# Differential attention: the second key chunk's maps are combined on GpSimd, and the first chunk is turned and applied first

## The chip, the cores and the metric

The kernel runs on the eight cores of one Trainium2 chip, each with its own 256 of the 2048 query rows. The metric is the device time in microseconds of the slowest core. Engines are named as in the profile: PE is TensorE, DVE is VectorE, ACT is ScalarE, POOL is GpSimd, SP issues transfers.

## The reference

One layer of a decoder: RMSNorm and a combined projection, then two kinds of attention side by side, the output projection, a gated feed-forward block and a last norm. The change touches only the differential attention, four heads with two score maps each:

```
sc = jnp.einsum('bqhd,bkhd->bhqk', qb, k) * scale
sc = jnp.where(causal, sc, -jnp.inf)
p = jax.nn.softmax(sc, axis=-1).reshape(b, DIFF_HEADS, 2, Q_BLOCK, s)
a = p[:, :, 0] - lam * p[:, :, 1]
return jnp.einsum('bhqk,bkhd->bqhd', a, v)
```

The other eight heads are stick-breaking attention: a product of sigmoids running backwards over the keys takes the place of softmax.

## The kernel before, in words

Every core owns two tiles of 128 query rows, t = 1 and t = 0. Keys come in two chunks of 1024, c = 0 and c = 1; tile 1 needs both, tile 0 only chunk 0. The attention runs through eight pairs g. Pairs 0 to 3 are stick-breaking heads, two to a pair; pairs 4 to 7 are the four differential heads, whose two maps are m = 0 and 1. A pair has six score steps: four for tile 1 (maps 0 and 1, each chunk 1 and then chunk 0) and two for tile 0. The function attention_plan writes down at which step ("time") each engine handles which piece, and every engine walks through that list by itself in the order given by events; semaphores hold the engines together.

A differential step goes like this. TensorE makes 128x1024 scores in one of two PSUM buffers (score, L993). VectorE takes their negated row maximum (maximum, L1171 for the chunk with the diagonal, L1173 otherwise), and for tile 1 the minimum of the two chunks' results (L1180, one column wide). ScalarE writes the exponentials to SBUF with their row sums (exponential, L1081), both chunks only when the pair of maxima is complete. The next scores wait until the buffer's exponentials are made.

When a tile's exponentials are all there, weigh (L1191 to L1194) makes the sums, their inverse and one ratio per row, which holds minus lambda; combine (L1200) adds the second map, times that ratio, to the first, in SBUF. TensorE turns the result in eight 128x128 transposes (turn, L1025), ScalarE copies it from PSUM (L1089), and TensorE multiplies it with the values (apply, L1040). ScalarE's finish (L1098, L1104) takes the output out with its sum of squares, GpSimd makes the power of -1/2 (rstd, L1274 and L1275), VectorE the norm (L1214), TensorE turns the result (lay, L1048), ScalarE and VectorE split it into a high and a low part (L1110 and mix_lo, L1220).

In between, VectorE also makes the low part of the chunks of w_out that are loaded ahead (out_lo, L1396). In pair 5's place it stands right behind the combine. In the stick-breaking pairs GpSimd makes differences of 1024 columns (L1265) behind VectorE's scans (L1161).

For tile 1 the two combines stand two steps apart in the plan: the first with the weigh, the second two steps later (one for the last pair), behind the maxima of the next pair's first two steps. The turns follow the same order, chunk 1 and then chunk 0.

Of the kernel before, what the change touches and what calls it, by code (L numbers as in the profile page):

```python
# [11 lines left out]
ALU = mybir.AluOpType  # L12
# [772 lines left out]
def attention_plan():  # L785

    steps, turns, plan = [], [], {}
    when = lambda time, what, entry: plan.setdefault(time, {}).setdefault(what, []).append(entry)
    for g in range(PAIRS):
        stick = g < STICKS
        for t in (1, 0):
            n = 2 * g + 1 - t
            first_step = len(steps)
            for m in range(2):
                for c in ((1, 0) if t else (0,)):
                    i = len(steps)  # L800
                    step = dict(i=i, g=g, t=t, m=m, c=c, n=n, stick=stick, diag=c == t, opens=c == t, closes=c == 0,
                                unit=2 * n + m, use=n - 2 * STICKS)
                    steps.append(step)
                    when(i, "score", step)
                    if stick:
                        turn = dict(step, u=len(turns), closes_out=m == 1 and c == 0)
                        turns.append(turn)

                        late = max(0, i + 2 - 6 * STICKS)
                        when(i + 3 + (late == 1), "turn", turn)  # L810
                        when(i + 4 + (1 + late if i + 2 >= 6 * STICKS else 0), "apply", turn)
            last = len(steps) - 1
            if not stick:
                when(last + 2, "weigh", dict(n=n, t=t, use=n - 2 * STICKS, through=last + 1))
                if g == PAIRS - 1:

                    turned_at = [last + 3, last + 4] if t else [last + 4]
                    applied_at = [time + 1 for time in turned_at]
                    combined_at = [last + 2, last + 3]
                else:  # L820

                    turned_at = [last + 4, last + 6] if t else [last + 6]
                    combined_at = [last + 2, last + 4] if t else [last + 4]
                    applied_at = [time + (1 if g == PAIRS - 2 and t == 0 else 2) for time in turned_at]
                for k, c in enumerate((1, 0) if t else (0,)):
                    turn = dict(g=g, t=t, c=c, n=n, m=0, stick=False, use=n - 2 * STICKS, u=len(turns), opens=c == t,
                                closes=c == 0, closes_out=c == 0)
                    turns.append(turn)
                    when(combined_at[k], "combine", turn)
                    when(turned_at[k], "turn", turn)  # L830
                    when(applied_at[k], "apply", turn)
            done = max(time for time, what in plan.items() if "apply" in what)
            when(done + 1, "finish", dict(n=n, g=g, t=t, stick=stick, use=n - 2 * STICKS, turns=len(turns)))
            when(done + 2, "norm", dict(n=n, g=g, t=t, stick=stick))
            if t == 0:
                when(done + 3, "lay", dict(g=g))
                when(done + 4, "low", dict(g=g))
    return steps, turns, plan
# [8 lines left out]
def set_of(use):  # L847

    return use % SETS if use else SETS
# [19 lines left out]
def attention_programs(nc, ctx, C, D, M, base):  # L869
# [35 lines left out]
    lambdas, lam_prod, junk = M["lambdas"], M["lam_prod"], M["junk"]  # L905
    z, turn_bank, o_bank = C["wide"], C["turn"], C["out_bank"]

    names = ["scored", "gated", "scanned", "differed", "ends_set", "maxed", "bounded", "exped", "weighed", "combined",
             "turned", "evacuated", "applied", "o_copied", "squared", "normed", "mixed", "laid", "mix_hi", "mix_lo",
             "lam_loaded", "lam_ready", "g_loaded", "dve_step", "pool_step"]  # L910
    S = {n: sem(n) for n in names}
# [97 lines left out]
    def tensor(pe):  # L1009
        def turn(u):  # L1010
            if u["stick"]:
                pe.wait_ge(S["differed"], u["u"] + 1)
                source = attn[u["u"] % ATTN_RING]
            else:
                pe.wait_ge(S["combined"], u["u"] - FIRST_DIFF + 1)
                source = probs[set_of(u["use"])][:, u["c"], :]
            for half in range(2):
                if u["u"] == 0:

                    pe.wait_ge(C["v_copied"], V_TILES)  # L1020
                else:
                    pe.wait_ge(S["evacuated"], 2 * u["u"] - 1 + half)
                for j in range(4):
                    k = 4 * half + j
                    mm = pe.transpose(turn_bank[half][:, j * P:(j + 1) * P], source[:, k * P:(k + 1) * P], C["ident"][:])  # L1025
                mm.then_inc(S["turned"], 1)

        def apply(u):
            g, n = u["g"], u["n"]
            pe.wait_ge(v_loaded[g % V_RING], 16 * (g // V_RING + 1))  # L1030
            if u["opens"] and n >= 2:
                pe.wait_ge(S["o_copied"], n - 1)
                if n % 2 and n >= 3:
                    pe.wait_ge(S["mix_lo"], (n - 3) // 2 + 1)
            cols = slice(u["m"] * HEAD_DIM, (u["m"] + 1) * HEAD_DIM) if u["stick"] else slice(0, COLS)
            for half in range(2):
                pe.wait_ge(S["evacuated"], 2 * u["u"] + half + 1)
                for j in range(4):
                    k = 4 * half + j
                    mm = pe.matmul(o_bank[n % 2][:, cols], attn_t[2 * (u["u"] % 2) + half][:, j * P:(j + 1) * P],  # L1040
                                   v_sb[g % V_RING][:, u["c"] * CHUNK_TILES + k, cols], start=u["opens"] and k == 0,
                                   stop=u["closes"] and k == CHUNK_TILES - 1)
            mm.then_inc(S["applied"], 1)

        def lay(e):
            pe.wait_ge(S["mixed"], 2 * e["g"] + 2)
            for t in range(TILES):
                mm = pe.transpose(o_bank[1][:, (2 + t) * P:(3 + t) * P], mix[e["g"] % 2][:, t, :], C["ident"][:])  # L1048
            mm.then_inc(S["laid"], 1)

        for time in range(LAST_TIME + 1):
            for what, entry in events(time):
                if what == "score":
                    if entry["i"] >= EARLY_STEPS:
                        score(pe, entry)
                elif what == "turn":
                    turn(entry)
                elif what == "apply":
                    apply(entry)
                elif what == "lay":  # L1060
                    lay(entry)
            M["tensor_ahead"](pe, time)
# [68 lines left out]
    def vector(dve):  # L1131
# [50 lines left out]
        def weigh(e):  # L1182
            held = set_of(e["use"])
            dve.wait_ge(S["exped"], e["through"] - FIRST_DIFF)
            if e["use"] >= SETS:

                dve.wait_ge(S["o_copied"], e["n"] - SETS + 1)
            sums = row_sum[held]
            parts = sums[:, 0:4:2]
            if e["t"]:  # L1190
                chain(dve.tensor_tensor(total[held], sums[:, 0:4:2], sums[:, 1:4:2], ALU.add))  # L1191
                parts = total[held]
            chain(dve.reciprocal(inverse[held], parts))
            chain(dve.scalar_tensor_tensor(out=ratio[held], in0=parts[:, 0:1], scalar=neg_lam, in1=inverse[held][:, 1:2],  # L1194
                                           op0=ALU.mult, op1=ALU.mult))

        def combine(u):
            held = set_of(u["use"])
            first, second = probs[held][:, u["c"], :], probs[held][:, 2 + u["c"], :]
            dve.scalar_tensor_tensor(out=first, in0=second, scalar=ratio[held], in1=first, op0=ALU.mult, op1=ALU.add)\  # L1200
               .then_inc(S["combined"], 1)

# [20 lines left out]
        for time in range(LAST_TIME + 1):  # L1223
# [12 lines left out]
            for what, entry in events(time):  # L1236
                if what == "score":
                    (scan if entry["stick"] else maximum)(entry)
                elif what == "weigh":
                    weigh(entry)  # L1240
                elif what == "combine":
                    combine(entry)
                elif what == "norm":
                    norm(entry)
                elif what == "low":
                    low_mix(entry)
            M["vector_ahead"](dve, time)

    def gpsimd(pool):
# [18 lines left out]
        def rstd(e):  # L1268
# [5 lines left out]
            chain(pool.tensor_scalar(var[n % 4][:, used], sum_sq[n % 4][:, used], 1.0 / width, EPS, ALU.mult, ALU.add))  # L1274
            pool.tensor_tensor(var[n % 4][:, used], var[n % 4][:, used], C["exponent"][:, used], ALU.pow).then_inc(S["normed"], 1)  # L1275

        for time in range(LAST_TIME + 1):
            for what, entry in events(time):
                if what == "score" and entry["stick"]:
                    differ(entry)  # L1280
                elif what == "finish":
                    rstd(entry)

# [468 lines left out]
```

## Time and profile before

| what | value |
|---|---|
| median of three runs | 805.27 us (788.17 to 878.97) |
| profiled execution, its own time | 787.97 us |
| its span, slowest core (core 0) | 786.1 us |
| spans of all cores | 777.8 to 786.1 us |
| busy: TensorE, weight load, VectorE, ScalarE, GpSimd | 749.6, 656.9, 429.3, 325.6, 143.1 us |

The profile is one execution. The trace shows when each instruction ran, and for an engine that sat idle, what ended the idle time. The differential pairs run from about 490 to 575 us of the span.

### The profile page before, as it was taken

The page shows a single profiled execution, that of the slowest core. Times are in us where ns is not written, and L with a number is a line of the kernel's source. Part 1 is how long each engine was busy: PE and PEld are TensorE (multiplying, and loading weights), DVE is VectorE, ACT ScalarE, POOL GpSimd, SP SyncE. Part 2 cuts the span into 40 slices and gives each one's busy share as a digit, 9 for nine tenths or more (in the row PEclk, how much of TensorE's full clock was granted, in tenths as well). Part 3 has the DMA queues.
Part 4 walks back from the last instruction along what each step waited for, and adds up shares of the span by engine and source line. Part 5 has one row for each costly group of instructions (what it writes and reads, how often), then busy time and mean ns, then how long its engine had stood idle before and what let it go on. Part 6 is the DMA issues. An engine that isn't in the chain of part 4 may idle for free.

```text
span 786.1 us, 11349 instructions; the slowest of 8 cores (777.8 to 786.1 us)
## 1 busy us (share of the span) xinstructions
PE 749.6 (95%) x4384; PEld 656.9 (84%) x4384; DVE 429.3 (55%) x584; ACT 325.6 (41%) x569; POOL 143.1 (18%) x130
## 2 busy tenths in 40 slices
PE   3999989999999999999999999899999999999997
PEld 2878878888888888888879888788988999999995
DVE  4688685456765000200047887788466556656653
ACT  4556364111122211311236666677555345335433
POOL 1255530233311000000026565000112000000000
PEclk9999999999999999999999999999999999999999
DMA  6536567334364611139956887584343655555521
GB/s 194 165 118 216 178 214 242 118 107 141 120 209 132 240 65 41 54 97 237 269 178 137 188 202 181 140 206 184 108 162 109 200 200 162 190 204 169 185 85 53
DMA packets 65765, 125.77 MB, mean 160 GB/s; under 512 B 6928, under 2 KB 27152, under 8 KB 65584
## 3 DMA queue, kind: packets, MB, share of 16 engines
q1 hardware_dynamic: 63568, 123.50, 52.4%
q10 hardware_dynamic: 2048, 1.41, 0.8%
q8 instruction: 35, 0.57, 0.3%
q14 instruction: 18, 0.15, 0.1%
q0 software_dynamic: 96, 0.14, 0.1%
HBM read 95.24 MB, written 28.61 MB: 158 GB/s over the span
## 4 chain that ended last, share of the span: by engine, by line
PE 66%; DVE 7%; issue 3%; POOL 3%; ACT 3%; DMA 2%; ACTq 0%; POOLq 0%; DVEq 0%
PE out L741 10%; PE turn L741 10%; PE wide L703 8%; PE out L1640 8%; PE turn L1640 8%; PE wide L1415 8%; PE out L703 3%; PE wide L993 3%; PE out L1040 3%; PE wide L741 3%; POOL a_attn L1265 2%; DVE wide L1171 2%; DVE a_product L1161 1%; DMA p_wraw<-in_w_qk 1%; PE wide L1424 1%
## 5 line engine op out<-in xcount | busy, mean ns | idle before, releaser
L703 PE MATMUL wide<-p_hhi,p_whi 128*128 128x512 f32 x184 | 74.9, 407 | 13.3 <-DVE p_wlo L548 9.5
L1449 DVE TENSOR_TENSOR f_wlo<-f_wraw,f_whi 128x1024 fp32r<-128x1024 f32 x66 | 77.3, 1219 | 11.1 <-ACT f_whi L1445 11.1
L1040 PEld LDWEIGHTS out<-a_v,a_attnt 128*128 128x128 f32 x576 | 69.7, 192 | 6.0 <-issue 3.4
L703 PE MATMUL wide<-p_hhi,p_wlo 128*128 128x512 f32 x184 | 73.3, 398 | 0.0
L703 PE MATMUL wide<-p_hlo,p_whi 128*128 128x512 f32 x184 | 73.1, 398 | 0.0
L1040 PE MATMUL out<-a_v,a_attnt 128*128 128x64 f32 (+1 forms) x576 | 69.3, 273 | 2.2 <-DVE mix_lo L1220 2.0
L1445 ACT ACTIVATE f_whi<-f_wraw 128x1024 fp32r<-128x1024 f32 x66 | 65.1, 1045 | 0.0
L453 ACT ACTIVATE p_out<-p_raw 128x512 fp32r<-128x512 f32 (+1 forms) x40 | 23.1, 582 | 93.1 <-DVE p_raw L600 85.6
L993 PE MATMUL wide<-a_k,a_q 128*128 128x512 f32 x192 | 56.4, 419 | 5.2 <-ACT a_probs L1081 4.4
L703 PEld LDWEIGHTS wide<-p_hhi,p_whi 128*128 128x128 f32 x184 | 35.4, 193 | 22.4 <-DVE p_wlo L548 9.5
L1089 ACT ACTIVATE a_attnt<-turn 128x512 f32<-128x512 f32 x72 | 39.1, 597 | 33.1 <-PE turn L1025 33.1
L1640 PE MATMUL turn<-f_h2hi,f_whi 128*128 128x256 f32 x176 | 50.0, 284 | 0.3 <-DVE f_h2lo L1530 0.3
L1640 PE MATMUL out<-f_h2hi,f_whi 128*128 128x256 f32 x176 | 49.9, 283 | 0.0
L1640 PE MATMUL out<-f_h2lo,f_whi 128*128 128x256 f32 x176 | 49.8, 283 | 0.0
L1640 PE MATMUL out<-f_h2hi,f_wlo 128*128 128x256 f32 x176 | 49.8, 283 | 0.0
L1640 PE MATMUL turn<-f_h2lo,f_whi 128*128 128x256 f32 x176 | 49.8, 283 | 0.0
L1640 PE MATMUL turn<-f_h2hi,f_wlo 128*128 128x256 f32 x176 | 49.8, 283 | 0.0
L1265 POOL TENSOR_TENSOR a_attn<-a_product 128x1024 f32<-128x1024 f32 x22 | 41.6, 1891 | 30.1 <-DVE a_product L1161 30.1
L993 PEld LDWEIGHTS wide<-a_k,a_q 128*128 128x128 f32 x192 | 33.5, 192 | 14.2 <-issue 9.5
L741 PE MATMUL turn<-p_vhi,p_hhi 128*128 128x512 f32 x112 | 43.6, 389 | 0.0
L741 PE MATMUL turn<-p_vhi,p_hlo 128*128 128x512 f32 x112 | 43.6, 389 | 0.0
L741 PE MATMUL turn<-p_vlo,p_hhi 128*128 128x512 f32 x112 | 43.6, 389 | 0.0
(198 smaller groups left out, 1837.3 us busy)
## 6 DMA issues: line engine op xcount, KB each, us to landing
k_scratch<-p_out SPq DMA_DIRECT2D x32, 512.0 KB, 3.6
a_k<-k_scratch SPq DMA_DIRECT2D x32, 512.0 KB, 10.0
f_wraw<-in_w_gate SPq DMA_DIRECT2D x22, 512.0 KB, 3.4
f_wraw<-in_w_up SPq DMA_DIRECT2D x22, 512.0 KB, 4.9
f_wraw<-in_w_down SPq DMA_DIRECT2D x22, 512.0 KB, 4.9
p_wraw<-in_w_qk SPq DMA_DIRECT2D x36, 256.0 KB, 5.0
p_xraw<-in_x_all SPq DMA_DIRECT2D x16, 512.0 KB, 4.7
v_scratch<-p_vout SPq DMA_DIRECT2D x32, 256.0 KB, 2.0
```

The lines of the kernel that those rows point to most:

```text
L453: act.activation(out_hi[o % OUTS][:, 0:w], raw[o % 2][:, 0:w], ACT.Copy).then_inc(out_hi_made, 1)
L703: mm = pe.matmul(bank[o % BANKS][:, 0:w], w_part[s][:, c, :], h_part[:, c, :], start=(c == 0 and i == 0), stop=(c == KC - 1 and i == 2))
L741: mm = pe.matmul(v_bank_of(m)[:], h_part[b][:, c, cols], w_part[c][:], start=(c == 0 and i == 0), stop=(c == KC - 1 and i == 2))
L993: mm = pe.matmul(out, query, keys, start=part == 0, stop=part == 1)
L1040: mm = pe.matmul(o_bank[n % 2][:, cols], attn_t[2 * (u["u"] % 2) + half][:, j * P:(j + 1) * P], v_sb[g % V_RING][:, u["c"] * CHUNK_TILES + ...
L1089: act.activation(attn_t[2 * (u["u"] % 2) + half][:], turn_bank[half][:], ACT.Copy).then_inc(S["evacuated"], 1)
L1171: found = dve.tensor_tensor_reduce(held_z, held_z, C["causal"][:], -1.0, 3e38, ALU.add, ALU.min, into)
L1265: pool.tensor_tensor(attn[i % ATTN_RING][:], held[:, at_col + 1:at_col + CHUNK + 1], held[:, at_col:at_col + CHUNK], ALU.subtract)\
L1415: mm = pe.matmul(z[t][:, cols], left, right[:, cols], start=False, stop=last and i == 2)
L1445: eng.activation(w_hi[q % RING][:], w_raw[q % RING][:], ACT.Copy).then_inc(S["w_hi"], 1)
L1449: dve.tensor_tensor(w_lo[q % RING][:], w_raw[q % RING][:], w_hi[q % RING][:].bitcast(F32), ALU.subtract).then_inc(S["w_lo"], 1)
L1640: mm = pe.matmul(into, w[slot][:, chunk], h[:, c, :], start=(c == 0 and i == 0), stop=(c == KC - 1 and i == 2))
```

## The change

For tile 1 the chunks are turned and applied in the order 0, 1. Both combines are planned at the time of the weigh. VectorE combines chunk 0 in one operation as before; GpSimd combines chunk 1, in a tensor_scalar that multiplies the second map by the ratio and a tensor_tensor that adds it to the first. Both wait for a new semaphore, "weighed", that the ratio increments; TensorE's turn of chunk 1 waits for another, "pooled". For tile 0 the sums are first copied to a tile of their own. GpSimd walks its list in the order of the plan, so that the new combine stands ahead of the rstd of the tiles finished later.

```diff
-                for k, c in enumerate((1, 0) if t else (0,)):
-                    turn = dict(g=g, t=t, c=c, n=n, m=0, stick=False, use=n - 2 * STICKS, u=len(turns), opens=c == t,
-                                closes=c == 0, closes_out=c == 0)
+                for k, c in enumerate((0, 1) if t else (0,)):
+                    turn = dict(g=g, t=t, c=c, n=n, m=0, stick=False, use=n - 2 * STICKS, u=len(turns), opens=c == 0,
+                                closes=c == t, closes_out=c == t)
                     turns.append(turn)
-                    when(combined_at[k], "combine", turn)
+                    when(combined_at[0], "combine", turn)
...
-                pe.wait_ge(S["combined"], u["u"] - FIRST_DIFF + 1)
+                if u["c"]:
+                    pe.wait_ge(S["pooled"], u["use"] // 2 + 1)
+                else:
+                    pe.wait_ge(S["combined"], u["use"] + 1)
...
-            parts = sums[:, 0:4:2]
             if e["t"]:
                 chain(dve.tensor_tensor(total[held], sums[:, 0:4:2], sums[:, 1:4:2], ALU.add))
-                parts = total[held]
-            chain(dve.reciprocal(inverse[held], parts))
-            chain(dve.scalar_tensor_tensor(out=ratio[held], in0=parts[:, 0:1], scalar=neg_lam, in1=inverse[held][:, 1:2],
-                                           op0=ALU.mult, op1=ALU.mult))
+            else:
+                chain(dve.tensor_copy(total[held], sums[:, 0:4:2]))
+            chain(dve.reciprocal(inverse[held], total[held]))
+            dve.scalar_tensor_tensor(out=ratio[held], in0=total[held][:, 0:1], scalar=neg_lam, in1=inverse[held][:, 1:2],
+                                     op0=ALU.mult, op1=ALU.mult).then_inc(S["weighed"], 1)
...
+            dve.wait_ge(S["weighed"], u["use"] + 1)
             dve.scalar_tensor_tensor(out=first, in0=second, scalar=ratio[held], in1=first, op0=ALU.mult, op1=ALU.add)\
...
-                elif what == "combine":
+                elif what == "combine" and entry["c"] == 0:
                     combine(entry)
...
+        def combine(u):
+            held = set_of(u["use"])
+            first, second = probs[held][:, u["c"], :], probs[held][:, 2 + u["c"], :]
+            pool.wait_ge(S["weighed"], u["use"] + 1)
+            chain(pool.tensor_scalar(second, second, ratio[held], None, ALU.mult))
+            pool.tensor_tensor(first, first, second, ALU.add).then_inc(S["pooled"], 1)
```

## Rows read from the trace of the kernel before

**Rows 1.** Head of the page.

```profile
span 786.1 us, 11349 instructions; the slowest of 8 cores (777.8 to 786.1 us)
```

**Rows 2.** Busy us (x instructions) per engine, then clock, DMA: third differential head.

```profile
535.10:550.10 15.00, 14.35 (x100) 12.59 (x99) 12.86 (x23) 11.40 (x27) 1.47 (x4) 1.00 0.39 142
```

**Rows 3.** Waits, 503.5 to 550 us: who waited for whom, total us, times, longest.

```profile
ACT a_probs L1081 <- DVE small L1180: 9.9, 6, 2.8
```

**Rows 4.** Instructions in order (start, us), VectorE: ratios, minima, combine, w_out's low part.

```profile
503.54 0.22 DVE L1194 SCALAR_TENSOR_TENSOR small<-small 128x1 f32<-128x1 f32 x1
...
507.39 0.16 DVE L1180 TENSOR_TENSOR small<-small 128x1 f32<-128x1 f32 x1
...
519.49 0.22 DVE L1194 SCALAR_TENSOR_TENSOR small<-small 128x1 f32<-128x1 f32 x1
519.75 1.28 DVE L1200 SCALAR_TENSOR_TENSOR a_probs<-a_probs,small 128x1024 f32<-128x1024 f32 x1
520.95 1.22 DVE L1396 TENSOR_TENSOR f_olo<-f_oraw,f_ohi 128x1024 fp32r<-128x1024 f32 x1
...
524.48 0.16 DVE L1180 TENSOR_TENSOR small<-small 128x1 f32<-128x1 f32 x1
...
535.10 0.22 DVE L1194 SCALAR_TENSOR_TENSOR small<-small 128x1 f32<-128x1 f32 x1
...
539.49 0.16 DVE L1180 TENSOR_TENSOR small<-small 128x1 f32<-128x1 f32 x1
...
550.13 0.22 DVE L1194 SCALAR_TENSOR_TENSOR small<-small 128x1 f32<-128x1 f32 x1
```

**Rows 5.** Instructions in order, VectorE: idle time (in brackets) behind the second combine.

```profile
510.63 1.23 DVE L1171 CUSTOM_DVE_ANT_0 wide<-wide,causal 128x1024 f32<-128x1024 f32 x1 [1.03 <-PE wide L993]
...
527.21 1.23 DVE L1171 CUSTOM_DVE_ANT_0 wide<-wide,causal 128x1024 f32<-128x1024 f32 x1 [0.65 <-PE wide L993]
```

**Rows 6.** Instructions in order, GpSimd and VectorE side by side.

```profile
441.00 1.89 POOL L1265 TENSOR_TENSOR a_attn<-a_product 128x1024 f32<-128x1024 f32 x1
441.07 2.10 DVE L1214 SCALAR_TENSOR_TENSOR a_mix<-a_oraw,small,g_mix 128x64 f32<-128x64 f32 x2 [0.31 <-POOL small L1275]
...
445.65 2.35 DVE L1161 TENSOR_TENSOR_SCAN a_product<-wide,a_product,small 128x1024 f32<-128x1024 f32 x1 [0.29 <-ACT wide L999]
448.08 1.89 POOL L1265 TENSOR_TENSOR a_attn<-a_product 128x1024 f32<-128x1024 f32 x1 [0.75 <-DVE a_product L1161]
449.20 2.29 DVE L1161 TENSOR_TENSOR_SCAN a_product<-wide,strict 128x1024 f32<-128x1024 f32 x1 [0.88 <-ACT wide L999]
...
509.12 0.47 DVE L1214 SCALAR_TENSOR_TENSOR a_mix<-a_oraw,small,g_mix 128x64 f32<-128x64 f32 x2
```

**Rows 7.** Groups on GpSimd by shape: count, busy us, mean ns, idle before.

```profile
L1265 POOL TENSOR_TENSOR a_attn<-a_product 128x1024 f32<-128x1024 f32 x22 | 41.6, 1891 | 30.1 <-DVE a_product L1161 30.1
L1503 POOL TENSOR_TENSOR f_squaresum<-f_squaresum,f_square 128x512 f32<-128x512 f32 x2 | 2.6, 1287 | 0.9 <-ACT f_square L1460 0.8
L394 POOL MEMSET p_cos<- 128x2048 f32 x1 | 1.8, 1817 | 0.0
...
L360 POOL TENSOR_TENSOR p_squaresum<-p_square,p_square 128x256 f32<-128x256 f32 x1 | 0.7, 732 | 7.0 <-ACT p_square L420 7.0
```

**Rows 8.** Instructions in order, TensorE: idle times in brackets; the last pair's second turn.

```profile
508.93 1.66 PE L993 MATMUL wide<-a_k,a_q 128*128 128x512 f32 x4 [2.22 <-ACT a_probs L1081]
...
531.16 1.17 PE L993 MATMUL wide<-a_k,a_q 128*128 128x512 f32 x4 [0.22 <-ACT a_probs L1081]
...
552.26 2.02 PE L1040 MATMUL out<-a_v,a_attnt 128*128 128x128 f32 x16 [1.09 <-DVE mix_lo L1220]
...
559.64 1.04 PE L1025 MATMUL turn<-ident_sb,a_probs 128*128 128x128 f32 x8
```

**Rows 9.** As rows 2, one microsecond of the first head; clock is the third last.

```profile
510.00:511.00 1.00, 1.00 (x5) 0.80 (x4) 0.37 (x1) 0.86 (x2) 0.00 (x0) 0.50 1.07 203
```

**Rows 10.** Chain that ended last, in order of time (start, us).

```profile
573.25 5.14 DMA f_oraw<-in_w_out
```

More of the change, by code:

```diff
@@ L906, in attention_programs @@
     z, turn_bank, o_bank = C["wide"], C["turn"], C["out_bank"]
-    names = ["scored", "gated", "scanned", "differed", "ends_set", "maxed", "bounded", "exped", "weighed", "combined",
+    names = ["scored", "gated", "scanned", "differed", "ends_set", "maxed", "bounded", "exped", "weighed", "combined", "pooled",
              "turned", "evacuated", "applied", "o_copied", "squared", "normed", "mixed", "laid", "mix_hi", "mix_lo",
@@ L1280, in gpsimd @@
                     differ(entry)
+                elif what == "combine" and entry["c"]:
+                    combine(entry)
                 elif what == "finish":
```

## The prediction

> **What bounds the kernel now.** I read the head of the page first, for the span [rows 1], then the chain of waits and the busy times of the differential stage, the only one that the change touches. TensorE is busy 14.35 of 15.00 us in the third differential head and VectorE 12.86 [rows 2]; neither is full, so what counts is who waits. ScalarE waits 9.9 us in this stage for the last small operation of a pair of maxima (L1180) [rows 3], and TensorE up to 2.22 us at once for ScalarE's exponentials [rows 8]. So the bound is a loop: scores (TensorE), two maxima and the small minimum L1180 (VectorE), exponentials (ScalarE), next scores. With two score buffers a pair can't start before the last pair's exponentials free them. What is put on VectorE ahead of L1180 lengthens the loop; what stands behind it may hide.
>
> **The parts.** I give times from the end of the ratio (L1194 start plus 0.22 us), where the wait "weighed" is released: 503.76, 519.71, 535.32 and 550.35 us for pairs 4 to 7 [rows 4].
>
> Removed: four second combines on VectorE, 1.28 us each as the first one [rows 4]. In pairs 4 to 6 this one stands behind L1180, and after it VectorE still idles 1.03 and 0.65 us until new scores [rows 5]; the third case is the same by its place. Removing it lengthens that idle time: gain 0. Pair 7's stands behind mix_lo, for which TensorE waited [rows 8], and ahead of nothing that is late: 0. If the idle time were not there, the four would be worth 5.1 us.
>
> Turned order: the same eight transposes and sixteen products, other operands, and the same issue slots: 0. The first chunk's combine keeps the place of the old first one. The second chunk's turn is asked latest for pair 7, at 559.64 us, 9.3 us after the ratio [rows 8]: what hides GpSimd's pair from TensorE is 9.3 us long. The copy added for short tiles (four times, 128x2, 0.16 us like other small ones in [rows 4]) stands behind L1180, in the idle time: 0. No DMA is issued or moved.
>
> Added on GpSimd: per pair a tensor_scalar and an add over 128x1024. For the add two-operand rows give 0.73 us at 256 columns and 1.29 at 512, so 0.56 per 256 more, and 2.40 at 1024; the subtraction over 1024 took 1.89 [rows 7]. I take 2.40, since the 512 row is an in-place add as the new one; 1.89 is the low end. For the tensor_scalar there is no row of size. Bounds: half of a 2048-column memset, 0.91, and the add's 2.40 [rows 7]; I take 1.0, nearest to the memset, because it too streams one tensor. GpSimd follows a wait by 0.08 us (a scan ends at 445.65 + 2.35 = 448.00, GpSimd begins at 448.08 [rows 6]).
>
> The cost is not GpSimd's time but **what it locks out**. In the stick-breaking stage GpSimd ran from 441.00 to 442.89; two VectorE norms (64 columns, both tensors in SBUF), begun at 441.07, took 2.10 us, ending at 443.17, where two take 0.47 without GpSimd [rows 6]. A scan whose one operand is in PSUM began at 449.20, inside GpSimd's 448.08 to 449.97, and took its 2.29 [rows 6]. So VectorE waits for a whole GpSimd operation where both its operands lie in SBUF, and not otherwise. The Trainium skill ("SBUF — State Buffer", Who interferes with whom) states this as an exclusive lock held for the whole instruction, given to the one that starts first; the trace agrees in the direction in which GpSimd holds it. By the rows alone, the new pair locks out the combine, the w_out rest (L1396), the norm and the small L1180, all with two SBUF operands; the maxima read scores from PSUM and run on.
>
> Who starts first: VectorE's combine follows the ratio by 0.03 to 0.04 us [rows 4], GpSimd would by 0.08 [rows 6]. I take VectorE first. Then the combine ends at +1.32, tensor_scalar at +2.32, the add runs from +2.40 to +4.80. L1180 now starts at:
> - pair 4: 507.39, +3.63. It waits to +4.80: **1.17 us**.
> - pair 5: 524.48, +4.77. Ahead of it stands the w_out rest, 1.22 us [rows 4], which competes with GpSimd's pair. If it goes first (ends 522.17), tensor_scalar ends at 523.17, the add at 525.65; if second, it ends at 523.25 and the add at 525.65 too. L1180 waits from 524.48 to 525.65: **1.17 us**.
> - pair 6: 539.49, +4.17: **0.63 us**.
> - pair 7: no more maxima; mix_lo reads PSUM: 0.
>
> Each is on the loop in full: ScalarE waits for L1180, TensorE for ScalarE. Later, GpSimd's small rstd comes behind the add, at +4.8 instead of at once, and the norm with it by about a microsecond; it falls into the idle time that the removed combine widened to over 1.8 us: 0. **Sum: 1.17 + 1.17 + 0.63 = 3.0 us.** It reaches the end: the layer behind is in order on TensorE, and its one long transfer wait, 5.14 us for w_out at 573.25 [rows 10], begins when VectorE frees the buffer behind attention, so it moves along. The profiled execution took 787.97 us, 1.87 above its span [rows 1]. 787.97 + 3.0 = **791.0 us**. The median of the runs shown, 805.27, lies 17.3 above that execution.
>
> The Trainium skill ("GPSIMD Engine Reference", Performance versus the Vector engine) has 4.50 us for an add over 2048 columns; half, 2.25, is an estimate, and it would make the sum 2.5 instead of 3.0.
>
> Bounds of the sum by [rows 7]: low 0.91 and 1.89, the pair ends at +4.20, delays 0.57, 0.57 to 0.99, 0.03, sum 1.2; high 2.40 and 2.40, +6.20, delays 2.57, 2.6, 2.03, sum 7.2. The low 0 comes where L1180, one element wide, isn't locked out; a gain is excluded only as far as the idle time holds.
>
> **The rivals.**
> (a) *GpSimd starts first.* For: the margin is 0.05 us, and on pairs of norms GpSimd did win. Then tensor_scalar (+0.08 to +1.08) holds back the combine to +2.36, 1.04 late, and the add runs to +4.84. Pair 4: L1180 at +4.67 waits to +4.84, 1.2 late. Pair 5: the w_out rest waits behind the add, to +6.06 instead of +2.46, 3.6 late, or goes ahead of it, 1.2. Pair 6: 1.04. Pair 7: mix_lo 1.04 late, and TensorE waits for it (1.09 us already [rows 8]). Sum 4.5 to 6.9: 792.5 to 794.9 us. The Trainium skill's lock (the same section) goes to the earlier starter: by it this rival is exactly the case of a late VectorE.
> (b) *Nothing is locked out that matters*: one-element operations slip through, or the add is at its low end. No change: 788.0 to 789.2 us. Against it: 64 columns were locked out [rows 6].
> (c) *VectorE relieved*: were the removed combine on the loop, 3 x 1.2 less: 784.4 us. Against it the idle times [rows 5].
> (d) *Slower by over 2%, GpSimd becomes the bound.* If the tensor_scalar with a scalar per row is a slow one, every delay of L1180 grows with it, and past 9.3 us after the ratio TensorE's second turn waits too [rows 8]. 2% is 15.8 us, 12.8 above my sum, 4.3 for each of three pairs: it decides from +9.1 on, a tensor_scalar of 5.3 us. It would give 804 us and more. Against it: no plain operation over 1024 columns on GpSimd took over 1.89 us [rows 7].
> (e) *The clock falls more often.* At pair 4 TensorE idled 2.22 us [rows 8], and in the stretch behind it the granted clock was 0.50, the 1.2 GHz level [rows 9]; the score group took 1.66 us where another took 1.17 [rows 8], 0.5 more. Longer idle times in pairs 5 and 6 could do the same: two groups each, 1 to 2 us on top, 792 to 793 us. Against it: after 1.09 us idle [rows 8] it stayed up.
>
> **The numbers.** Chances: forecast 0.45, (a) 0.20, (b) 0.17, (c) 0.04, (d) 0.04, (e) 0.10. For the kernel itself the range is 787.5 (b) to 797.2 (the high price, 7.2, and 2 for the clock). But with no change in code the runs shown reach from 788.17 to a median of 805.27; a median of the new kernel may stand as high, 805.27 + 3.0, so the high end is 808. Of a measurement of this kernel 2% is about what can be told from no change. Faster by more: 0.01, only (c) with more than the trace holds. Slower by more: (d) and a little of (a) with (e), 0.05. Within: 0.94.
>
> **What would show it.** In the changed trace: GpSimd's tensor_scalar begins when the first combine ends, at about +1.3; the add takes 1.9 to 2.4 us; L1180 of pairs 4 to 6 starts or ends late, at the add's end; VectorE's idle time ahead of the next maximum grows by about 1.2 us; the second turn waits for nothing. Wrong, if the combine itself takes over 2 us (a), if L1180 stays at +3.6 to +4.8 (b), if the third head's stage is shorter than 15.0 us (c), or if the tensor_scalar takes over 3 us (d).

## The result

The changed kernel is slower, by little: three executions took 795.46, 796.94 and 798.47 us against 788.17 and 789.44 before, a ratio of 1.0107 with a 95% interval of 1.0087 to 1.0128, some 8.4 us. (Executions in which one die ran at a lower clock are left out, in this and in all comparisons below.) My 791.0 had the sign and not the size.

Nearly all of it arises in the differential stage. I measure that stage between the starts of the ratio (the scalar_tensor_tensor of weigh) of pairs 4 and 7, which stands in every kernel:

| kernel | pair 4 to 5 | 5 to 6 | 6 to 7 | sum |
|---|---|---|---|---|
| before, core 0 (all cores) | 15.95 (14.50 to 16.06) | 15.61 | 15.03 | 46.59 (45.15 to 46.70) |
| changed, core 0 (all cores) | 18.66 (17.54 to 18.66) | 16.79 | 18.28 | 53.73 (52.76 to 53.73) |

On core 0 the sum grew by 7.1 us, and the whole span by 6.8, from 786.1 to 792.9 us. The two profiled executions lie 7.5 us apart (787.97 and 795.46); the last microsecond of the 8.4 I have not placed.

The page of the changed kernel shows these groups on GpSimd (core 0; count, busy us, mean ns):

```profile
L1285 POOL TENSOR_SCALAR a_probs<-a_probs,small 128x1024 f32<-128x1024 f32 x4 | 16.8, 4196 | 30.9 <-DVE small L1197 30.9
L1286 POOL TENSOR_TENSOR a_probs<-a_probs 128x1024 f32<-128x1024 f32 x4 | 9.5, 2371 | 0.3
```

The add took 2.37 us, as estimated. The tensor_scalar is recorded with 4.20, which is not all its own. Pair 4 on core 0, instructions in order of time (start, us), VectorE and GpSimd:

```profile
504.09 0.22 DVE L1197 SCALAR_TENSOR_TENSOR small<-small 128x1 f32<-128x1 f32 x1
504.34 1.28 DVE L1204 SCALAR_TENSOR_TENSOR a_probs<-a_probs,small 128x1024 f32<-128x1024 f32 x1
504.41 3.94 POOL L1285 TENSOR_SCALAR a_probs<-a_probs,small 128x1024 f32<-128x1024 f32 x1 [5.65 <-DVE small L1197]
507.94 0.16 DVE L1183 TENSOR_TENSOR small<-small 128x1 f32<-128x1 f32 x1
508.02 0.35 DVE L1195 COPY small<-small 128x2 f32<-128x2 f32 x1
508.43 2.38 POOL L1286 TENSOR_TENSOR a_probs<-a_probs 128x1024 f32<-128x1024 f32 x1
508.61 2.21 DVE L1197 SCALAR_TENSOR_TENSOR small<-small 128x1 f32<-128x1 f32 x1
511.17 0.73 POOL L1279 TENSOR_TENSOR small<-small,exponent 128x2 f32<-128x2 f32 x1
511.93 0.48 DVE L1218 SCALAR_TENSOR_TENSOR a_mix<-a_oraw,small,g_mix 128x64 f32<-128x64 f32 x2 [1.10 <-POOL small L1279]
```

The combine kept its 1.28 us, so the tensor_scalar let it go first; from the combine's end at 505.62 to its own at 508.35 are 2.7 us. In pair 5 it took 4.99, since there the w_out rest (1.22) ran beside it as well. GpSimd's pair of operations ends 6.5 us after the ratio (ratio's end 504.31, add's end 510.81), not 4.8. The minimum L1183 (L1180 of before, [rows 4]) ran through at 0.16, during the tensor_scalar. What waited was the short tile's ratio (2.21 instead of 0.22), held by the add, and then the norm, since rstd (the power of -1/2 that the norm needs) stood behind the pair on GpSimd; rstd ended last (511.90, the ratio 510.82), so it set the norm. TensorE waited for that norm (core 0, in order):

```profile
512.47 0.69 PE L1051 MATMUL out<-ident_sb,a_mix 128*128 128x128 f32 x2 [1.81 <-DVE a_mix L1218]
512.80 2.06 PE L993 MATMUL wide<-a_k,a_q 128*128 128x512 f32 x4
514.66 3.53 PE L1043 MATMUL out<-a_v,a_attnt 128*128 128x128 f32 x16
```

In pair 6 the minimum itself fell into the add. GpSimd, VectorE, ScalarE and TensorE of core 0:

```profile
543.88 2.35 POOL L1286 TENSOR_TENSOR a_probs<-a_probs 128x1024 f32<-128x1024 f32 x1
543.95 2.30 DVE L1183 TENSOR_TENSOR small<-small 128x1 f32<-128x1 f32 x1
546.28 1.11 ACT L1084 ACTIVATE a_probs<-wide,small 128x1024 f32<-128x1024 f32 x1 [3.90 <-DVE small L1183]
547.62 3.14 PE L993 MATMUL wide<-a_k,a_q 128*128 128x512 f32 x8 [2.54 <-ACT a_probs L1084]
```

One column took 2.30 us in place of 0.16; ScalarE and TensorE waited behind it. TensorE's clock fell after both waits. Busy us (x instructions) of core 0 in stretches, then granted clock, DMA share, GB/s:

```profile
512.00:514.00 2.00, 1.53 (x5) 1.34 (x6) 1.61 (x4) 0.38 (x1) 0.00 (x0) 0.50 0.83 173
514.00:517.00 3.00, 3.00 (x14) 2.81 (x13) 2.07 (x3) 0.65 (x1) 0.00 (x0) 0.50 0.97 227
...
545.00:547.60 2.60, 0.08 (x1) 0.01 (x1) 2.06 (x5) 1.32 (x3) 1.95 (x3) 1.00 0.81 194
547.60:550.00 2.40, 2.38 (x7) 1.79 (x8) 1.18 (x2) 2.37 (x6) 0.00 (x0) 0.73 0.99 283
550.00:552.00 2.00, 2.00 (x9) 1.81 (x9) 1.31 (x3) 0.24 (x2) 0.74 (x2) 0.50 0.92 313
```

0.50 is the 1.2 GHz level. Before, it fell in pair 4 too [rows 9], but for some 3 us, being back at 1.00 in 513 to 514 us; in pair 6 it did not fall at all (1.00, [rows 2]). At this level sixteen products took 3.53 us, where another group in the changed kernel took 1.95. The chain of waits, 503.5 to 558 us on core 0 (total us, times, longest):

```profile
ACT a_probs L1084 <- DVE small L1183: 14.1, 6, 3.9
...
PE wide L993 <- ACT a_probs L1084: 7.2, 5, 2.5
...
DVE a_mix L1218 <- POOL small L1279: 2.2, 3, 1.1
PE out L1051 <- DVE a_mix L1218: 1.8, 1, 1.8
```

The first was 9.9 us before [rows 3]; the last two are new.

### The profile page after: what moved, and what is told of

Read it like the earlier page. It is cut to its first block, busy times and chain, and to the rows that moved or that the text cites. A ratio compares the mean times of both kernels' runs of the same rounds, so it can differ in the third digit from the quotient of the medians.

```text
span 793.7 us, 11357 instructions; the slowest of 8 cores (787.2 to 793.7 us)
## 1 busy us (share of the span) xinstructions
PE 750.8 (95%) x4384; PEld 658.4 (83%) x4384; DVE 433.0 (55%) x584; ACT 325.9 (41%) x569; POOL 168.6 (21%) x138
## 4 chain that ended last, share of the span: by engine, by line
PE 67%; DVE 6%; POOL 5%; issue 3%; ACT 2%; DMA 2%; ACTq 0%; POOLq 0%; DVEq 0%
PE out L741 10%; PE turn L741 10%; PE wide L703 9%; PE out L1653 8%; PE turn L1653 8%; PE wide L1428 7%; PE out L703 4%; PE out L1043 3%; PE wide L993 3%; PE wide L741 3%; POOL a_attn L1269 2%; DVE a_product L1164 1%; PE turn L1028 1%; PE wide L1437 1%; DVE wide L1174 1%
## 5 line engine op out<-in xcount | busy, mean ns | idle before, releaser
L1043 PEld LDWEIGHTS out<-a_v,a_attnt 128*128 128x128 f32 x576 | 71.7, 197 | 6.2 <-issue 3.4
L1043 PE MATMUL out<-a_v,a_attnt 128*128 128x64 f32 (+1 forms) x576 | 71.1, 278 | 2.2 <-DVE mix_lo L1224 2.0
```

## The experiments

My theory after the result, **Q**: the loss comes from where GpSimd's pair of operations stands. It has two prices: rstd is queued behind the pair, and the add holds VectorE's small operations. The rivals are that the turned order or the copy costs (**O**), and that any work of GpSimd beside this loop costs, wherever it stands (**W**). A "sum" is the stretch from pair 4's ratio to pair 7's, given as the range over the eight cores.

**The turned order alone.**

```diff
-                    when(combined_at[0], "combine", turn)
+                    when(combined_at[k], "combine", turn)
...
-                elif what == "combine" and entry["c"] == 0:
+                elif what == "combine":
```

GpSimd's combine is dropped. 

> The turned order alone: chunk 0 is turned and applied first, VectorE makes both combines at the old two places, the copy for short tiles and the semaphore 'weighed' stay, GpSimd gets nothing. Theory Q (the loss of some 7 us between pair 4's ratio and pair 7's comes from GpSimd's pair: its length of 6.4 to 6.9 us holds the rstd behind it, and its add locks out small VectorE operations): the distance from pair 4's ratio to pair 7's is 46.6 us as before, not 53.7, ratio of times 1.000 (0.998 to 1.002). Rival O (order, copy or the new waits cost): 1.004 or more, and the 46.6 us grow by 3 us or more.

Measured: ratio 1.0000 (0.9972 to 1.0029), sums of 45.1 to 46.7 us. O falls.

**The add alone on GpSimd.**

```diff
-            chain(pool.tensor_scalar(second, second, ratio[held], None, ALU.mult))
```

> GpSimd's tensor_scalar is left out (the second map is added without its factor), the add stays. This takes 2.7 us off a pair that the trace shows at 6.4 to 6.9. Theory Q: the add starts when VectorE's combine ends, at +1.3, and ends at +3.7 in pairs 4 and 6, at about +4.8 in pair 5 where VectorE's w_out rest goes first; rstd is then in time for the norm, and the small minimum (at +3.63, +4.77, +4.17) is held by 0.3 us at most: pair 4's ratio to pair 7's 46.6 to 47.3 us, ratio of times 1.000 to 1.002. My old working with a tensor_scalar of 1.0 us would leave 3 us with it, so about 0 to 0.5 without. Rival W (any work of GpSimd beside this loop costs, whatever its length): half of the loss stays, 1.005.

Measured: sums of 52.8 to 54.2 us; one execution took 802.30. A miss: I expected next to no loss. (This kernel leaves out the factor on the second map, so its output is not the layer's.) Pair 4, core 0, VectorE and GpSimd in order:

```profile
502.52 3.51 DVE L1204 SCALAR_TENSOR_TENSOR a_probs<-a_probs,small 128x1024 f32<-128x1024 f32 x1
...
502.56 2.38 POOL L1285 TENSOR_TENSOR a_probs<-a_probs 128x1024 f32<-128x1024 f32 x1 [5.61 <-DVE small L1197]
```

Though VectorE's record starts 0.04 us earlier, the add got in first and the combine took 3.51 in place of 1.28, in all four pairs. This is my rival (a), which the changed kernel escaped. All minima took their 0.16 us here: the loss is the combine ahead of them.

**The same pair two steps later.**

```diff
-                    when(combined_at[0], "combine", turn)
+                    when(last + 4 if c and g < PAIRS - 1 else combined_at[0], "combine", turn)
...
-            pool.wait_ge(S["weighed"], u["use"] + 1)
+            pool.wait_ge(S["weighed"], u["use"] + (2 if u["g"] < PAIRS - 1 else 1))
```

> The same two operations on GpSimd, full work, but for pairs 4 to 6 they stand two steps later in the plan, behind the rstd of the tile before, and wait for the short tile's ratio as well (about +4.4 us); pair 7 stays. Theory Q: rstd is no longer held back, the add runs from about +7.2 to +9.6, where VectorE only has maxima (one operand in PSUM), and TensorE's second turn is asked at +9.5 to +10.6: pair 4's ratio to pair 7's within 46.6 to 47.6 us, ratio of times 0.999 to 1.003. Rival W (the work itself, or the lock wherever it falls): still 53 us, 1.008. Rival T (the second turn then waits for the pair): TensorE idle ahead of that turn by 0.5 us or more in each of three pairs, 1.002 to 1.004.

Measured: ratio 1.0025 (0.9998 to 1.0052), sums of 47.8 to 48.6 us, of which pair 5 to 6 16.9. Both operations are there and most of the loss is gone: W falls. The rest is mostly the add again, on a later minimum (GpSimd, VectorE, core 0):

```profile
519.20 2.88 POOL L1285 TENSOR_SCALAR a_probs<-a_probs,small 128x1024 f32<-128x1024 f32 x1 [1.34 <-DVE small L1197]
522.16 2.36 POOL L1286 TENSOR_TENSOR a_probs<-a_probs 128x1024 f32<-128x1024 f32 x1
523.54 0.99 DVE L1183 TENSOR_TENSOR small<-small 128x1 f32<-128x1 f32 x1
```

In pair 5 the norm also waited 0.47 us for an rstd behind the add. Rival T of the expectation came in part: TensorE's second turn waited for the add in pairs 5 and 6, 0.60 and 0.59 us, but the scores behind it then waited another 0.26 for the exponentials, so it was the minimum that counted. No combine runs beside the tensor_scalar here, and it is recorded with 2.85 to 2.88 us in pairs 4 to 6.

**The queue without reading.**

```diff
+            pool.wait_ge(S["weighed"], e["use"] + 1)
+            for _ in range(10):
+                chain(pool.memset(C["strict"][:].bitcast(F32), 0.0))
```

stands in the pair's place; both combines are on VectorE. 

> VectorE makes both combines (order turned, as in the first of these runs), and in the place of the pair GpSimd runs ten chained memsets of 128x512 float32 on a tile that nobody reads any more, about 6.2 us from the ratio of the long tile on. They read nothing, so what is left is that rstd stands behind them. Theory Q: pairs 4 and 5 lose what the changed kernel lost there (2.7 and 1.2 us, norms that wait for rstd), pair 6 little (0 to 0.8 us in place of 3.3), no small VectorE operation takes over 0.5 us: sum 3 to 5 us, ratio of times 1.004 to 1.006. Rival L (the lock alone makes the loss): no loss, 1.000. Rival W: all of it, 1.009.

Measured: ratio 1.0051 (1.0029 to 1.0073), sums of 47.9 to 49.4 us. GpSimd and VectorE in pair 4, core 0:

```profile
502.55 5.77 POOL L1281 MEMSET strict<- 128x512 f32 x10 [5.59 <-DVE small L1194]
...
509.42 0.48 DVE L1215 SCALAR_TENSOR_TENSOR a_mix<-a_oraw,small,g_mix 128x64 f32<-128x64 f32 x2 [1.17 <-POOL small L1276]
```

The first combine keeps its time (1.29 us), and the norm waits for rstd as in the changed kernel. So the queue without the add costs 2 to 3 us of the 7, nearly 2 of them in pair 4 (mean of the cores; less than the 3 to 5 that I wrote; the memsets end 0.7 us sooner than the pair). Pairs 5 and 6 lost 0.4 us each, and that is not the queue alone: VectorE's second combine, which this kernel still has, held rstd's first operation there (1.05 and 0.47 us in place of 0.19). The memsets held one thing, the short tile's copy (0.39 us in pair 4); VectorE was idle behind it anyway.

**Two two-operand operations.**

```diff
-            chain(pool.tensor_scalar(second, second, ratio[held], None, ALU.mult))
+            chain(pool.tensor_tensor(second, second, ratio[held].to_broadcast([P, CHUNK]), ALU.mult))
```

> The scaling on GpSimd is a tensor_tensor with the ratio broadcast along the row, in place of the tensor_scalar; all else as in the changed kernel. So far: beside a tensor_scalar VectorE's combine took its 1.28 us and GpSimd waited; beside an add at the same place (the run with the add alone) the combine took 3.51. Theory F (a two-operand GpSimd operation gets in first when both engines are released by the same ratio, a tensor_scalar doesn't): the combine takes 3.5 us in all four pairs, the pair is about 5 us, loss from pair 4's ratio to pair 7's 7 to 10 us. Rival N (VectorE is first by its 0.04 us, and the add-only run was something else, for instance data): the combine stays at 1.28, and the loss is 3 to 6 us since the scaling is 0.3 us shorter than 2.7.

Measured: 802.65 us, sums of 54.7 to 56.2. Pair 4, core 0:

```profile
502.12 3.02 DVE L1204 SCALAR_TENSOR_TENSOR a_probs<-a_probs,small 128x1024 f32<-128x1024 f32 x1
...
502.16 1.90 POOL L1285 TENSOR_TENSOR a_probs<-a_probs,small 128x1024 f32<-128x1024 f32 x1 [5.60 <-DVE small L1197]
504.13 3.21 POOL L1286 TENSOR_TENSOR a_probs<-a_probs 128x1024 f32<-128x1024 f32 x1
```

The shorter scaling (1.90) made it worse (the changed kernel's sums are 52.8 to 53.7): it holds the combine (3.02), then the waiting combine holds the add (3.21).

**The scaling alone on GpSimd,** VectorE adds at the old second place.

```diff
+            dve.wait_ge(S["pooled"], u["use"] // 2 + 1)
+            dve.tensor_tensor(first, first, second, ALU.add).then_inc(S["combined"], 1)
...
-            chain(pool.tensor_scalar(second, second, ratio[held], None, ALU.mult))
-            pool.tensor_tensor(first, first, second, ALU.add).then_inc(S["pooled"], 1)
+            pool.tensor_scalar(second, second, ratio[held], None, ALU.mult).then_inc(S["pooled"], 1)
```

> GpSimd only scales the second map (tensor_scalar), VectorE adds it at the old second place, two steps later (the last pair: one). Full work. Theory Q with what the runs showed (a tensor_scalar yields to VectorE, only a two-operand operation holds it): no VectorE operation with two SBUF operands over 0.5 us late; rstd runs from +4.2 (pair 5: up to +5.4), the norm is in time or 0.5 us late: pair 4's ratio to pair 7's 46 to 47.5 us (45.1 to 46.7 without a change). Rival L (any reading GpSimd operation locks): the minima or combines show 1 to 3 us, sum 50 us or more.

Measured: 788.61 us, sums of 45.2 to 46.7, as with the order alone. The tensor_scalar at its 3.94 us costs nothing.

**The add alone, behind VectorE's combine.**

```diff
-            pool.wait_ge(S["weighed"], u["use"] + 1)
+            pool.wait_ge(S["combined"], u["use"] + 1)
```

The scaling is left out here as well, so the output is not the layer's. 

> As the run with the add alone (scaling left out), but GpSimd's add waits for VectorE's combine instead of for the ratio, so it can't be first. Theory F: the combine is back at 1.28 us; the add runs from +1.4 to +3.8; then the small minimum is at most 0.3 us late in pairs 4 and 6, and in pair 5 the w_out rest waits for the add, 2.4 us: pair 4's ratio to pair 7's 47 to 49.5 us in place of 52.8 to 54.2. Rival W (the add beside the loop costs wherever it stands): 52 us or more.

Measured: sums of 45.1 to 46.6 us; lower than I wrote, since in pair 5 the w_out rest got in ahead of the add. So in the add-only run the whole loss was the add being first. The one execution took 793.02, through core 0 alone (span 791.2, the others 779.0 to 784.6), whose clock was 0.91 from 560 to 600 us; I do not know why.

**Quarters.**

```diff
+            for k in range(4):
+                part = slice(k * CHUNK // 4, (k + 1) * CHUNK // 4)
+                done = pool.tensor_tensor(first[:, part], first[:, part], second[:, part], ALU.add)
```

> The changed kernel with GpSimd's add cut into four of 256 columns, all else the same; full work. The pair gets longer by about 0.5 us (four times 0.73 in place of 2.38). Theory H (a two-operand GpSimd operation holds VectorE's two-operand ones for its whole length, and lets go between two): pair 6's small minimum waits 0.7 us at most in place of 2.2, and pair 6's stretch falls from 18.2 to 18.5 us to 15.7 to 16.5; pairs 4 and 5, where rstd behind the pair holds the norm, keep their loss (17.5 to 18.7 and 16.8 us) or grow by up to 0.5: sum from pair 4's ratio to pair 7's 50.5 to 52 us against 52.8 to 53.7. Rival Q0 (the queue behind the pair is all of it): sum as before or longer, 53 us and more.

Measured: 793.09 us; pair 6 to 7 16.1 to 16.2 us, sums of 51.3 to 52.2. Pair 6, core 0:

```profile
542.77 2.79 POOL L1288 TENSOR_TENSOR a_probs<-a_probs 128x256 f32<-128x256 f32 x4
...
542.84 0.67 DVE L1183 TENSOR_TENSOR small<-small 128x1 f32<-128x1 f32 x1
546.40 0.35 DVE L1218 SCALAR_TENSOR_TENSOR a_mix<-a_oraw,small,g_mix 128x128 f32<-128x128 f32 x1 [2.21 <-POOL small L1279]
```

The minimum took 0.67 in place of 2.30, and a quarter takes 0.70 (2.79 for four): the hold lasts one instruction. The Trainium skill ("SBUF — State Buffer", Who interferes with whom) has the pair of ports locked for the whole instruction; the first two rows agree. It also has a VectorE instruction with two SBUF inputs contend with a GpSimd instruction that reads SBUF; the add bears that out, the tensor_scalar, beside which L1183 took its 0.16 us, does not, and the measurement decides. The norm still waits for rstd, and pairs 4 and 5 keep their loss.

**The pair taken apart.** The tensor_scalar stays; the add gets an event of its own and waits for the norm that stands ahead of it ("mixed" counts the norms made):

```diff
+                        when(last + 4 if g < PAIRS - 1 else combined_at[0], "add", turn)
...
+            if u["g"] < PAIRS - 1:
+                pool.wait_ge(S["mixed"], {4: 8, 5: 9, 6: 11}[u["g"]])
+            pool.tensor_tensor(first, first, second, ALU.add).then_inc(S["pooled"], 1)
```

> GpSimd's pair is taken apart: the tensor_scalar stays at the ratio, the add stands two steps later, behind the rstd of the tile before and behind its norm, for pairs 4 to 6; full work, both operations on GpSimd. Theory Q and H together (the loss is rstd queued behind the add, and small VectorE operations held by the add; the tensor_scalar holds nothing): rstd ends at +5 to +6, the add runs from about +6 to +9, where VectorE only has maxima; no minimum is over 0.3 us late, no norm holds the next maximum: 45.1 to 47.3 us from pair 4's ratio to pair 7's, ratio of times 0.999 to 1.002. Rival W (five microseconds of GpSimd beside this loop cost wherever they stand): 49 us and more. Rival T (TensorE's second turn at +9.5 comes to wait): TensorE idle ahead of it, 0.3 us or more a pair.

Measured: sums of 45.1 to 46.6 us; 787.72 and 788.63 us, beside 786.44 and 788.83 of the kernel before (two each, too few for an interval). Pair 6, core 0, VectorE and GpSimd:

```profile
538.70 0.16 DVE L1185 TENSOR_TENSOR small<-small 128x1 f32<-128x1 f32 x1
539.50 0.35 DVE L1220 SCALAR_TENSOR_TENSOR a_mix<-a_oraw,small,g_mix 128x128 f32<-128x128 f32 x1
543.85 0.16 DVE L1185 TENSOR_TENSOR small<-small 128x1 f32<-128x1 f32 x1
...
539.93 2.39 POOL L1294 TENSOR_TENSOR a_probs<-a_probs 128x1024 f32<-128x1024 f32 x1 [0.47 <-DVE a_mix L1220]
```

The add lies between the two minima and behind the norm; nothing waits for it. The tensor_scalar stands where it stood in the changed kernel, with its 3.94 and 4.99 us. The same work, with the add alone at another moment, costs nothing that these runs show.

**Filling what the old kernel still loses.** Nothing on GpSimd:

```diff
-                        when(i + 4 + (1 + late if i + 2 >= 6 * STICKS else 0), "apply", turn)
+                        when(i + 4 + (1 + 3 * late if i + 2 >= 6 * STICKS else 0), "apply", turn)
...
-O_SPLIT_AT = {(20, 34, 38)[j]
+O_SPLIT_AT = {(20, 38, 44)[j]
```

> The kernel before, with two things moved and nothing given to GpSimd: the last stick-breaking product (16 matmuls, about 1.9 us) stands two steps later, in the stretch of pair 4 where TensorE idled 2.2 us and its clock then fell on some cores; and the low parts of w_out's chunks 1 and 2 stand at later steps where VectorE idled, no longer between pair 5's combine and its next maximum. Cores without the fall took 14.5 us from pair 4's ratio to pair 5's, cores with it 15.7 to 16.1. Theory C (fall and w_out rest are what the old kernel still loses there): 14.5 us or less on all cores in that stretch, 0.5 to 1 us less in pair 5's, ratio of times 0.996 to 0.999. Rival: the idle time comes back elsewhere, 1.000.

Measured: ratio 0.9995 (0.9984 to 1.0007). Pair 5 to 6 gave 0.6 us on every core (15.0), pair 4 to 5 14.5 on six cores, but 15.2 and 17.0 on two, where the clock fell all the same. Not told apart from no change. No version here beats the kernel before.

## Why the prediction was wrong

- **The bound** was right: a loop through VectorE's minimum, with idle time behind it. **Removed** and **turned order** at 0 were right: 1.0000 with the order alone; with the pair taken apart, VectorE has no second combine and the sums are the same 45.1 to 46.6; and no second turn waited in the changed kernel.
- **The tensor_scalar** was the first step to fail: taken at 1.0 us from the memset, bounded by 2.40, it took 2.7 of its own. So the pair ended 6.5 us after the ratio in place of 4.8. The Trainium skill ("GPSIMD Engine Reference", Engine selection) has one-input operations at roughly line rate; with a scalar per row this one was slower than the two-input add (2.37), and the measurement decides.
- **What it locks out**: I had every reading GpSimd operation hold every two-operand VectorE operation, and L1180 late by 1.17, 1.17 and 0.63. The add does hold them, the tensor_scalar lets most through. So L1180 was on time in pairs 4 and 5, and 2.14 late in pair 6, where the longer pair put the add on it. Had the sum used 2.7 with this rule, it would have come to 8.2 us (2.9, 2.9 and 2.4): close to the measured loss, and for a wrong reason.
- **rstd behind the pair**: costed at 0, with the idle time behind the removed combine as its cover. That failed too, because the pair was longer: the norms of pairs 4 and 5 began 7.62 and 8.41 us after the ratio in place of 5.36 and 6.50, so 2.3 and 1.9 us late against a cover of 1.8, and in pair 4 TensorE itself waited for the norm (1.81 us), a wait that the prediction did not have. In the changed kernel this is the larger share: pairs 4 and 5 lost 2.7 and 1.2 us on core 0 with no minimum held, pair 6 lost 3.25. The memset run, in which GpSimd holds nothing but a copy, lost 2 to 3 us.
- **Who starts first**: VectorE did, but not for my reason. A margin of 0.04 us did not save the combine from a two-operand operation.
- **The clock** was a rival with 0.10; it came, in pair 6 newly and in pair 4 for longer; at the 1.2 GHz level sixteen products cost 1.6 us more (3.53 against 1.95). That the falls follow the longer waits is read from the rows; no run took them away alone.
- **Sum**: 3.0 us forecast, 7.1 in the stage and 8.4 in the ratio. Two of the three executions lie below 797.2, the upper end for the kernel itself. The range up to 808 held because it was drawn to the spread of the runs shown; it confirms nothing of the working.

Still open: why a tensor_scalar lets VectorE's operations pass. It was not always so: in the run two steps later a pair of norms beside its start took 1.38 us instead of 0.47.

## What to carry to other kernels

An operation moved to an idle engine costs by where it stands. List what queues behind it on that engine, and which VectorE operations with two operands in SBUF, even of one column, fall into its time. Here it cost nothing where VectorE only read PSUM and the small operations in the queue had gone ahead; cutting it into quarters shortened the hold. A duration without a row of its own kind (here a scalar per row) needs a wide upper bound.

## What the runs showed of the hardware

- On GpSimd over 128x1024, a tensor_scalar with a scalar per row took 2.7 us of its own (2.85 to 2.88 recorded where no combine ran beside it), an add of two tiles 2.37, a product with a broadcast operand 1.90.
- Released by the same VectorE instruction, a two-operand GpSimd operation gets in ahead of VectorE's combine (3.51 and 3.02 us in place of 1.28), a tensor_scalar waits for it (3.94, and 4.99 with two VectorE operations).
- Beside a GpSimd add, a one-column VectorE operation loses as much as a wide one: 2.30 us in place of 0.16, and 3.51 in place of 1.28. A 128x2 copy waited even for the tensor_scalar (0.35 us) and for a memset (0.39), in place of 0.16.
